# Even layer of a hybrid decoder step: earlier fill of the small buffers and of ring slots 18 and 19, and a store of the sample states in two halves

**Trace summary.** One profiled execution on the slowest core, in us unless ns is written; L12 is line 12 of the kernel. 1 busy time (PEld: TensorE's weight loads), 2 busy tenths in 40 slices (PEclk: granted clock), 3 DMA queues, 4 the chain that ended last, 5 costly groups with the idle time before them and its releaser, 6 DMA issues.

```text
span 1032.9 us, 18465 instructions
## 1 busy us (share of the span) xinstructions
PE 950.7 (92%) x6925; PEld 594.3 (58%) x6925; DVE 431.9 (42%) x1131; ACT 229.2 (22%) x497; POOL 88.6 (9%) x199
## 2 busy tenths in 40 slices
PE   8999989899989998998898799999999999987975
PEld 7777767676886365553443354578544755434622
DVE  3732555554855353543454220254102464433523
ACT  3321135544401041111110031230000421101102
POOL 6333232042000000000000000000000000000000
PEclk9999999999979999999999899999999999999998
DMA  9961167885902699999999995263694699999995
GB/s 286 250 190 44 44 222 237 290 307 201 349 2 98 236 339 388 415 421 419 418 421 418 368 347 163 93 211 114 247 404 133 233 371 405 420 418 420 420 411 179
DMA packets 98992, 293.15 MB, mean 284 GB/s; under 512 B 16972, under 2 KB 59004, under 8 KB 73519
## 3 DMA queue, kind: packets, MB, share of 16 engines
q1 hardware_dynamic: 84308, 267.64, 68.4%
q0 software_dynamic: 5152, 17.05, 5.2%
q10 hardware_dynamic: 9434, 7.19, 2.2%
HBM read 286.69 MB, written 5.16 MB: 283 GB/s over the span
## 4 chain that ended last, share of the span: by engine, by line
PE 74%; DMA 12%; DVE 7%; SPq 3%; ACT 2%; issue 2%; ACTq 0%; DVEq 0%
PE ps L1016 10%; PE ps L1486 7%; PE ps L1832 6%; PE ps L1500 6%; PE ps L1765 5%; DMA arena<-in_moe_w_up 5%; PE ps L1854 5%; PE ps L1556 3%; PE ps L1130 3%; DMA out_delta_sample<-arena 3%; PE ps L1614 3%; DMA arena<-in_moe_w_down 3%; PE ps L940 2%; PE ps L1143 2%; PE ps L1219 1%
## 5 line engine op out<-in xcount | busy, mean ns | idle before, releaser
L1016 PE MATMUL ps<-hT,arena 128*128 128x288 f32 x448 | 110.0, 407 | 0.0
L1500 PE MATMUL ps<-arena,hT 128*32 128x512 f32 x768 | 91.9, 634 | 14.3 <-DMA arena<-in_moe_w_up 10.2
L1486 PE MATMUL ps<-lvl,htok 128*128 128x128 f32 (+1 forms) x768 | 95.4, 281 | 6.4 <-DVE x L2746 6.4
L1486 PEld LDWEIGHTS ps<-lvl,htok 128*128 128x128 f32 x768 | 90.2, 191 | 16.7 <-issue 12.2
L1016 PEld LDWEIGHTS ps<-hT,arena 128*128 128x128 f32 x448 | 84.6, 190 | 23.5 <-issue 0.5
L1500 PEld LDWEIGHTS ps<-arena,hT 128*32 128x32 f32 x768 | 26.2, 116 | 74.4 <-issue 74.0
L1832 PE MATMUL ps<-arena 128*128 128x288 f32 x256 | 63.5, 406 | 0.0
L1765 PE MATMUL ps<-arena,hT 128*128 128x512 f32 x128 | 56.2, 595 | 0.0
L1832 PEld LDWEIGHTS ps<-arena 128*128 128x128 f32 x256 | 48.0, 190 | 13.0 <-issue 0.4
L2732 DVE TENSOR_SCALAR hT<-ps,nw 128x128 f32<-128x128 f32 (+1 forms) x64 | 22.7, 355 | 73.3 <-PE ps L1486 73.0
L1556 PE MATMUL ps<-arena,cst 128*32 128x512 f32 x448 | 51.0, 595 | 1.3 <-ACT cst L2137 1.3
(11 more groups left out here) (534 smaller groups left out, 1391.4 us busy)
## 6 DMA issues: line engine op xcount, KB each, us to landing
arena<-in_moe_w_gate SPq DMA_DIRECT2D x64, 1024.0 KB, 16.9
arena<-in_moe_w_up SPq DMA_DIRECT2D x52, 1024.0 KB, 15.6
arena<-in_moe_w_down SPq DMA_DIRECT2D x48, 1024.0 KB, 19.0
arena<-in_cache_k SPq DMA_DIRECT2D x64, 256.0 KB, 3.9
arena<-in_cache_v POOLq DMA_DIRECT2D x64, 256.0 KB, 4.0
arena<-in_w_in_odd SPq DMA_DIRECT2D x16, 1024.0 KB, 10.9
arena<-in_w_in_even SPq DMA_DIRECT2D x14, 1024.0 KB, 9.1
arena<-in_moe_w_down SPq DMA_DIRECT2D x48, 256.0 KB, 7.5
```

What stands on the lines that cost most here:

```text
L1016: last = mm(ps[:, c % 4, 0:T], w[:, k, P * (c % 2):P * (c % 2 + 1)], hT[:, k, :], start=k == 0, stop=k == KD - 1)
L1486: last = mm(ps[:, row_bank(k), 0:w], htok[:, i, P * k:P * (k + 1)], pl[:, i, 0:w], start=i == 0, stop=i == 2)
L1500: last = mm(ps[EC * j:EC * (j + 1), q % 2, :], xgT[q % 2][:, k, EC * j:EC * (j + 1)], ring[:, sl:sl + 2, DE * k:DE * (k + 1)], start=k == ...
```

**Starting point.**

| | before |
|---|---|
| time, median of 3 runs | 1034.3 us (1033.07 to 1034.56) |
| the profiled execution: its own time / its span | 1034.5 us / 1032.9 us |
| busy: TensorE (PE), VectorE (DVE), ScalarE (ACT), GpSimd (POOL) | 92%, 42%, 22%, 9% |
| chain that ended last: PE, DMA, DVE | 74%, 12%, 7% |
| in that chain: store of the sample states | 3% |
| DMA over the whole span | 293.15 MB, mean 284 GB/s |

**Computes.**

```python
for layer in range(DEPTH):                       # 2 layers; even: attention + gated DeltaNet
    hp = rms_norm(xp, norm_mix[layer]); hs = rms_norm(xs, norm_mix[layer])
    ...
    mp, k1, v1, lf1, sd1, sc1 = even_mixer(hp, conv0, s0, None, *prm)
    ...
def gated_delta_chunked(q, k, v, g, beta, s0):   # in even_mixer; s0 is state_delta for the samples
    ...
        S = S * gl[..., None, None] + jnp.einsum('nhcd,nhce->nhde', k_dec_c, v_new)
    ...                                          # the last S is the output delta_sample (8 x 4 x 128 x 128)
def hier_moe(h, w_rg, w_re, w_gate, w_up, w_down):
    ...                                          # routing: group, then the top 2 of 8 experts
    hg = jnp.einsum('nld,edf->nlef', h, w_gate)  # 32 experts, 1024 x 256 each
    hu = jnp.einsum('nld,edf->nlef', h, w_up)
    act = jax.nn.silu(hg) * hu * gates.astype(h.dtype)[..., None]
    return jnp.einsum('nlef,efd->nld', act, w_down)
```

**Patch.** The order of the loads in `fill_even` is changed. Slots 18 and 19 and all small buffers but the last are now loaded behind a wait for the last mixed head (`dl_mixed` at `HB`) and for the twelfth output store, ahead of the load of slot 0; before, slots 18 and 19 waited for the complete new residual (`x_new` at 3), and the small buffers came last, behind slots 8 and 9. The store of the sample states is split: its first half goes out after four updates and its second half after eight. Slot 8 is loaded when the first half has been stored, slot 9 when the second has. The last small buffer is loaded at the end, when the router has run. ScalarE's program now also waits for the first half's completion (`s0_stored` at 16) before it issues the second half.

```diff
--- before.py
+++ after.py
@@ -578,10 +578,9 @@
                 if j == 2 * QE or u == 0:
                     sp.wait_ge(s.dn_ps, past(layer, r, NQ, q))
 
-            def homes_load(layer):
-                for i, (tile_, n_pieces) in enumerate(homes):
-                    if i == len(homes) - 1:
-                        sp.wait_ge(s.rl_ps, 2 * layer + 1)
+            def homes_load(layer, which):
+                for i in which:
+                    tile_, n_pieces = homes[i]
                     at = sum(n for _, n in homes[:i])
                     for e in range(at // KD, (at + n_pieces - 1) // KD + 1):
                         k0, k1 = max(at - KD * e, 0), min(at + n_pieces - KD * e, KD)
@@ -602,19 +601,23 @@
                 sp.wait_ge(s.dl_vexp, NB)
                 for u in (14, 15, 16, 17):
                     moe_load(0, 0, u)
-                over_weights(6, 7, 0)
+                over_weights(6, 7)
+                sp.wait_ge(s.dl_mixed, HB)
+                sp.wait_ge(s.out_misc, 16 * 12)
+                for u in range(18, RSLOTS):
+                    moe_load(0, 0, u)
+                homes_load(0, range(len(homes) - 1))
+                over_weights(0)
                 sp.wait_ge(s.dl_su, 8)
                 for u in (10, 11, 12, 13):
                     moe_load(0, 0, u)
+                sp.wait_ge(s.s0_stored, 16)
+                moe_load(0, 0, 8)
                 over_weights(1)
-                sp.wait_ge(s.x_new, 3)
-                sp.wait_ge(s.out_misc, 16 * 12)
-                for u in range(18, RSLOTS):
-                    moe_load(0, 0, u)
-                sp.wait_ge(s.s0_stored, 16)
-                for u in (8, 9):
-                    moe_load(0, 0, u)
-                homes_load(0)
+                sp.wait_ge(s.s0_stored, 32)
+                moe_load(0, 0, 9)
+                sp.wait_ge(s.rl_ps, 1)
+                homes_load(0, range(len(homes) - 1, len(homes)))
 
             def fill_odd():
 
@@ -639,7 +642,7 @@
                 sp.wait_ge(s.x_new, 9)
                 for u in range(18, RSLOTS):
                     moe_load(1, 0, u)
-                homes_load(1)
+                homes_load(1, range(len(homes)))
 
             def refill_quarter(layer, u, qr):
                 q, j, e = u // MSLOTS, u % MSLOTS, place_of(u)
@@ -2096,8 +2099,12 @@
             A_(osr[:, :], ps[:, 6, 0:T], ACT.Sqrt, scale=1.0 / DB, bias=epsb).then_inc(s.dl_rms, 1)
             act.wait_ge(s.dl_st_out, 1)
             act.dma_start(t["delta_prompt"][0, 0].rearrange("h k v -> k h v"), Sp[:, 1]).then_inc(s.out_misc, 16)
-            act.wait_ge(s.dl_su, 8)
-            act.dma_start(t["delta_sample"][0].rearrange("b h k v -> k (b h) v"), S0[:, :, :]).then_inc(s.s0_stored, 16)
+            for q in range(2):
+                act.wait_ge(s.dl_su, HB * (q + 1))
+                if q:
+                    act.wait_ge(s.s0_stored, 16)
+                act.dma_start(t["delta_sample"][0, 4 * q:4 * q + 4].rearrange("b h k v -> k (b h) v"),
+                              S0[:, 4 * HB * q:4 * HB * (q + 1), :]).then_inc(s.s0_stored, 16)
 
             def moe(layer, n_):
                 norm_stats(n_)
```

**After the run.** The edit cost 0.69% of the run time.

The change makes the kernel slower: 1040.88 us median (1039.06 to 1042.77, 7 runs) against 1033.07 us (1029.72 to 1034.84, 7 runs) for the kernel before, a ratio of 1.0069 with a 95% interval of 1.0049 to 1.0088. The profiled execution of the changed kernel has a span of 1040.3 us, that of before 1032.9 us.

The account below looks back on a forecast made before the run. The prediction took DMA to bound the kernel, through TensorE's waits of 3.6 and 6.5 us. One lead of 6.7 us, not added twice, was taken as 7 us won with almost no ScalarE cost: 1027.3 us, range 1021 to 1032.

Parts of the forecast that it names:

- the time of the first half: Sample-state store: issued near 350 us, the first half takes half of 27.7 us, lands near 364 us; ScalarE's next work barely moves.
- The strongest way to the other side: First half takes 27.7 us, ScalarE's next work moves 13 us; less 7 us won, about 1040 us; chance of slower 0.08.
- The gain: First MoE's loads: 7 us won, from a 6.7 us lead against 10.1 us of TensorE waits.
- one of its reasons: First MoE turn: the 3.6 us wait goes since the small buffers arrive some 20 us before their use.
- the 3.6 us wait for the last small buffer: TensorE's wait in the first MoE turn, predicted to go entirely.
- the 6.5 us that TensorE later waits for weights: TensorE's largest wait for weights later in this MoE, predicted to shrink through the same lead of the loads.
- The lead of 6.7 us: Load stream: filling the 342 to 357.3 us gap to about 340 GB/s puts it 6.7 us ahead at 421 GB/s.

**Why the prediction was wrong.**

- **The main cause of the slowdown is that ScalarE stands still until the first half of the store of the sample states has landed, 25.2 us after its issue, because the moved loads starve that store.** ScalarE's next work, the squares for the MoE's norm, starts at 373.8 us instead of 360.2, and the first gathers of the MoE (the matmuls that collect each expert's tokens) come 40.0 us behind the last state update instead of 27.8. With that one wait taken out (each half with a semaphore of its own) and all else of the change kept, the kernel took 1030.6 us, against 1040.9 with it, and the distance was 27.8 us again.
- **The step that failed is the time of the first half.** The prediction took half of the 27.7 us that the whole store took in the kernel before, since it has half of the bytes, and so a landing near 364 us, just in time; it landed at 373.3. That duration does not go by bytes. In the kernel before, the store moved 0.11 MB in 4 us while loads stood beside it and 0.94 MB in 4 us once they were done, between 380 and 384 us; its 27.7 us were mostly the wait for the loads' queue to run dry. The change puts 15 loads of 9.3 MB in all into that queue between 341.6 and 357.1 us, so the first half had company until about 371 us. Alone, with the store split but the loads in their old order, the same half landed in 5.4 us; beside the moved loads but with rows of 8 KB instead of 512 B, in 9.1 us.
- **The strongest way to the other side was the right path, and its chance of 0.08 was far too small.** It said that the first half might take the whole 27.7 us, hold ScalarE's next work, the copy of the router's input into `hT`, back by 13 us and end near 1040 us. The half took 25.2 us and the copy came 9.9 us later, by its distance from the last state update. From that copy to its end the router then took 2.2 us more, at a lower clock of TensorE, which the prediction did not have; so the gathers came 12.1 us later. The gain that the prediction set against this was 7 us, where the MoE won 4.3. That the time, 1040.9 us, agrees with it so closely is in part luck. The trace held what was needed to choose: the packets of the store's queue, four microseconds at a time, show when its bytes really moved.
- **The gain was put too high, and one of its reasons was wrong.** The prediction had 7 us from one lead of the loads, which was to end the 3.6 us wait for the last small buffer and most of the 6.5 us that TensorE later waits for weights. With the new order alone, the store in one piece and no wait on ScalarE, the kernel took 1029.4 us: 3.1 us less than before by the medians, 0.49% (0.30% to 0.68%) or 5 us by the ratio of the runs, and the MoE of layer 0 ran 5.0 us shorter (4.3 in the changed kernel). The gap between 342 and 357 us filled, from 156 to 357 GB/s. The 3.6 us wait went, but not because the small buffers came early: it was for `wr`, the one small buffer that is still loaded last. Its load landed 14.3 us behind the first gathers before, 6.3 us ahead of them in the changed kernel and 3.2 us behind them with the new order alone, as the other small buffers no longer stood before it in the queue.
- **The lead of 6.7 us did not last.** Once all slots are full, SyncE waits until the first turn frees one: 14.8 us in the changed kernel, where the DMA engines then carried 28 GB/s between 388 and 396 us, and 9.2 us with the new order alone. The next gate load was then issued 14.9 us behind the gathers in both, against 18.2 before. These 3.3 us are about the wait for `wr` that had gone, so the loads came earlier only by about as much as TensorE did; this is read from the traces, and no run isolates it. The later waits for weights, 6.5 us before (4.0 and 2.5), stood at 6.9 us in the changed kernel (4.1 and 2.8) and 4.6 us with the new order alone (4.1 and 0.5). For the 4.1 us the view names no releaser; that they are the wait of 4.0 us is read from their place.
- **The sum.** By the two profiles: +12.1 us up to the gathers, -4.3 us in the MoE, +1.1 us behind it, and -1.6 us because this execution stood earlier before the change acts: +7.4 us.

**What to carry to other kernels.**

Do not put a wait for a store's landing into the program of an engine whose next work is on the path, unless the store lands with room to spare beside the worst load traffic; give each piece a semaphore of its own instead. The time from issue to landing of a transfer with short rows, measured beside another queue, says how long that queue was busy, so it is not divided by bytes: look at the packets of each queue in short windows. When loads are moved into a gap, ask which small transfer lived in that gap and who waits for it, and count the lead only as far as there are free slots to load into.

**What the runs showed of the hardware.**

- Two queues that both hold work share the DMA engines packet for packet, whatever the packets' sizes: 224 to 224 in 4 us with store rows of 512 B (0.11 MB beside 1.57 MB), and 112 to 103 with rows of 8 KB (0.83 MB beside 0.88 MB). The size of a row therefore sets a transfer's share as long as another queue is full.
- The wait cost more than its length. TensorE stood idle from 367.2 to 376.3 us, and the granted clock, 1.00 for the same router matmuls in the kernel before, was 0.63 in the 8.3 us that followed; at the start of them, from 376 to 380 us, it was 0.50, which is the level of 1.2 GHz. The first fence is the changed kernel's windows from 376 us on (columns as above), the second the same work in the kernel before, which took 5.6 us there; the 2.7 us between them and the 9.2 us of waiting make up nearly all of the 12.1 us.

```profile
376.00:380.00 4.00, 3.65 (x11) 1.81 (x12) 0.46 (x1) 2.04 (x6) 0.00 (x0) 0.50 1.02 403
...
376.30:384.60 8.30, 8.25 (x26) 3.86 (x26) 1.19 (x4) 2.34 (x6) 0.00 (x0) 0.63 0.91 321
```
```profile
368.50:374.10 5.60, 5.54 (x27) 2.77 (x25) 1.19 (x4) 1.98 (x6) 0.00 (x0) 1.00 1.02 414
```
